# Storing the weight matrices slab by slab in DRAM

**Profiler page.** How to read it: one execution, slowest core, us unless ns; L and a number is a source line. 1 busy time by engine, 2 the same in 40 slices (tenths; PEclk the granted TensorE clock), 3 DMA queues, 4 the chain that set the end, 5 groups by cost and what they waited for, 6 DMA issues and landing times.

```text
span 1760.9 us, 33110 instructions; the slowest of 8 cores (1748.1 to 1760.9 us)
## 1 busy us (share of the span) xinstructions
PE 1670.9 (95%) x13836; PEld 1186.3 (67%) x13836; DVE 513.5 (29%) x940; ACT 518.5 (29%) x977; POOL 153.5 (9%) x112
## 2 busy tenths in 40 slices
PE   2699999998998979999999999999999999999998
PEld 2587676676664544456666666666666689999997
DVE  3408826567563443432111111111111100000015
ACT  3527537676664765111010010010100101101012
POOL 1000210112222000001010100101010000000000
PEclk9899999999999999989999999999999999999999
DMA  9866556676879934329756659585766466666665
GB/s 217 195 102 133 92 73 96 124 120 124 158 152 194 236 78 112 138 99 137 97 64 81 73 72 132 59 94 60 85 70 75 48 111 94 91 90 91 91 115 195
DMA packets 268048, 196.72 MB, mean 112 GB/s; under 512 B 5211, under 2 KB 256603, under 8 KB 263567
## 3 DMA queue, kind: packets, MB, share of 16 engines
q0 software_dynamic: 210304, 111.15, 52.1%
q1 hardware_dynamic: 57309, 82.41, 15.2%
q10 hardware_dynamic: 288, 1.05, 0.1%
HBM read 271.11 MB, written 27.91 MB: 170 GB/s over the span
## 4 chain that ended last, share of the span: by engine, by line
PE 88%; DMA 4%; DVE 2%; ACT 2%; issue 1%; SPq 1%; POOL 0%; ACTq 0%; DVEq 0%; POOLq 0%
PE PS L634 50%; PE PS L1319 17%; PE PS L1179 6%; PE PS L522 3%; PE PS L554 3%; DMA arena<-w_in 2%; PE PS L717 2%; PE PS L1004 1%; SPq L978 1%; PE PS L1341 1%; PE PS L463 1%; DMA arena<-xall 1%; DMA arena<-arena 1%; PE PS L878 0%; PE PS L1204 0%
## 5 line engine op out<-in xcount | busy, mean ns | idle before, releaser
L634 PE MATMUL PS<-arena 128*128 128x344 bf16 (+4 forms) x6144 | 923.6, 311 | 10.8 <-DVE arena L961 10.0
L634 PEld LDWEIGHTS PS<-arena 128*128 128x128 bf16 x6144 | 596.9, 98 | 317.2 <-issue 13.7
L1319 PE MATMUL PS<-arena 128*128 128x256 bf16 x2816 | 309.0, 273 | 0.0
L1319 PEld LDWEIGHTS PS<-arena 128*128 128x128 bf16 x2816 | 274.9, 98 | 31.8
L1275 DVE TENSOR_TENSOR arena<-PS,arena 128x352 bf16<-128x352 f32 (+1 forms) x132 | 68.6, 520 | 544.5 <-PE PS L634 539.2
L1273 ACT ACTIVATE arena<-PS 128x352 f32<-128x352 f32 (+1 forms) x132 | 60.7, 460 | 554.4 <-PE PS L634 554.4
L1179 PE MATMUL PS<-arena 128*128 128x512 bf16 x512 | 115.0, 384 | 2.0 <-ACT arena L1029 1.7
L1328 ACT ACTIVATE arena<-arena 128x256 bf16<-128x256 f32 x64 | 26.7, 417 | 287.6 <-DVE arena L1326 287.6
L1326 DVE TENSOR_TENSOR arena<-PS,arena 128x256 f32<-128x256 f32 x64 | 27.2, 425 | 257.0 <-PE PS L1319 249.4
L1179 PEld LDWEIGHTS PS<-arena 128*128 128x128 bf16 x512 | 50.3, 99 | 62.5 <-issue 5.8
L345 POOL DMA_DIRECT2D arena<-w_gate x22 | 25.1, 1143 | 707.4 <-PE PS L634 492.8
(11 more groups left out here) (155 smaller groups left out, 1124.8 us busy)
## 6 DMA issues: line engine op xcount, KB each, us to landing
arena<-w_in POOLq DMA_DIRECT2D x32, 1024.0 KB, 12.3
arena<-xall SPq DMA_DIRECT2D x24, 1024.0 KB, 9.8
arena<-w_gate POOLq DMA_DIRECT2D x22, 1024.0 KB, 14.0
arena<-w_up POOLq DMA_DIRECT2D x22, 1024.0 KB, 16.9
arena<-w_down POOLq DMA_DIRECT2D x8, 2816.0 KB, 25.7
arena<-arena SPq DMA_DIRECT2D x128, 65.8 KB, 5.3
arena<-sh SPq DMA_DIRECT2D x16, 512.0 KB, 4.5
shn<-arena SPq DMA_DIRECT2D x16, 512.0 KB, 5.4
```

What stands on the lines that cost most here:

```text
L634: ins = e.matmul(ps(b)[:, 0:n], wv[:, k, m * 128:(m + 1) * 128], src3[:, k, c0:c0 + n], start=(k == 0), stop=(k == 15))
L1319: ins = e.matmul(ps(b)[:, 0:256], hm3[:, k, ti * 128:ti * 128 + 128], wv[:, k, :], start=(k == 0), stop=(k == NFF - 1))
```

**Old kernel.**

| what | value |
|---|---|
| median time | 1762.72 us (three runs, 1761.05 to 1763.18) |
| profiled execution: time, span of the slowest core | 1762.6 us, 1760.9 us |
| PE / PEld busy | 1670.9 / 1186.3 us |
| DVE / ACT / POOL busy | 513.5 / 518.5 / 153.5 us |
| PE idle until the first 77 us are over, longest waits | 15.3 us for a DVE result, 14.1 us for w_in, 10.4 us for a DVE result |
| DMA share, 0 to 30, 30 to 60, 60 to 90 us | 0.96, 1.10, 0.70 |
| DMA packets | 268048, 256603 of them under 2 KB |

**Computes.**

```python
z = rmsnorm(h) @ w_in                                # (2048 x 6144)
q, f, i, og, ga, gb = split(z)                       # six pieces of 1024 columns
fgate = lb + (1 - lb) * sigmoid(f)                   # group A: gated linear recurrence
S_t = diag(fgate_t) S_{t-1} + (1 - fgate_t) i_t^T ;  o_t = S_t^T silu(q_t)
o_a = rms_per_head(o) * hgrn_g * silu(og)
u = ga * sigmoid(gb)                                 # group B: convolution
o_b = silu(groupnorm(causal_depthwise_conv31(u)))
h = h + concat(o_a, o_b) @ w_out                     # (2048 x 2048)
hf = rmsnorm(h)
h = h + (silu(hf @ w_gate) * (hf @ w_up)) @ w_down   # 5632 wide
y = rmsnorm(h)
```

**Patch.** The host stores every weight matrix as a list of slabs: for each slab and each partition, the 16 (w_down: 44) row pieces that this partition gets lie one behind the other. A slab of w_in, w_gate or w_up is then 16 KB per partition in one piece (8 KB after the cast), of w_out 32 KB, of w_down 44 KB, where it was 16 or 44 pieces of 1 or 2 KB. The kernel's transfers take the slab as it lies. What lands in SBUF, the number of transfers and the order on the engines stay.

```diff
-    w_in = dt("w_in", [D, 6144], F32, kind="ExternalInput").ap()
-    w_out = dt("w_out", [D, D], F32, kind="ExternalInput").ap()
...
+    w_in = dt("w_in", [24, 128, 4096], F32, kind="ExternalInput").ap()
+    w_out = dt("w_out", [4, 128, 8192], F32, kind="ExternalInput").ap()
+    w_gate = dt("w_gate", [NFF // 2, 128, 4096], F32, kind="ExternalInput").ap()
+    w_up = dt("w_up", [NFF // 2, 128, 4096], F32, kind="ExternalInput").ap()
+    w_down = dt("w_down", [8, 128, NFF * 256], F32, kind="ExternalInput").ap()
...
-    w_in_v = w_in.rearrange("(k p) n -> p k n", p=128)
...
-            wbop.append(dma("pool", w3(wb[i], 256), w_in_v[:, :, c0:c0 + 256], wr=[wb[i].r], key="wb%d" % i,
+            wbop.append(dma("pool", wb[i].b, w_in[c0 // 256], wr=[wb[i].r], key="wb%d" % i,
                             nb=2.1e6))
...
-            dma("pool", w3(wo[i], 512), w_out_v[:, :, i * 512:(i + 1) * 512], wr=[wo[i].r], key="wo%d" % i, nb=4.2e6)
+            dma("pool", wo[i].b, w_out[i], wr=[wo[i].r], key="wo%d" % i, nb=4.2e6)
...
-            dma("pool", w3(wD[i], 256), view[:, :, c0:c0 + 256], wr=[wD[i].r], key="wD%d" % i, nb=2.1e6)
+            dma("pool", wD[i].b, view[c0 // 256], wr=[wD[i].r], key="wD%d" % i, nb=2.1e6)
...
-            dma("pool", w3(w, 256), w_down_v[:, :, cb * 256:(cb + 1) * 256], wr=[w.r], key="wE%d" % (cb % 2), nb=5.8e6)
+            dma("pool", w.b, w_down[cb], wr=[w.r], key="wE%d" % (cb % 2), nb=5.8e6)
...
+    def slabs(w, n):
+        w = np.asarray(w, f32)[0]
+        k, m = w.shape[0] // 128, w.shape[1] // n
+        return np.ascontiguousarray(w.reshape(k, 128, m, n).transpose(2, 1, 0, 3).reshape(m, 128, k * n))
+
+    w_in0 = slabs(w_in, 256)
+    w_out0 = slabs(w_out, 512)
...
```

**Outcome.** Run time went up by 2.1%.

The kernel after takes 1799.34 us (median of four runs, 1798.41 to 1801.37) against 1762.56 us before (median of four): a ratio of 1.0212, 95% interval 1.0194 to 1.0229. The forecast was 1752 us, about 10 us less than before; the kernel is 37 us slower.

The account below looks back on a forecast made before the run. TensorE was taken to set the pace over most of the span, with transfers deciding only the first 77 us and the convolution's shifted copies. A 10 to 12 us start gain against a 2 us copy charge gave 1752 us, range 1738 to 1769.

Parts of the forecast that it names:

- The price of the bytes: Weight queue: a 1.05 MB slab would cost about 6.8 us of the engines instead of 8.65, by the other queues' rate.
- The gain at the start: First 77 us, up to the V products: cheaper bytes and earlier slabs together gain 10 to 12 us, carried on afterwards.
- 7 us from cheaper bytes: Start chain: four weight slabs at the lower price save 7 us before the chain reaches 60 us.
- 3 to 6 us from order: Start: weight queue gets more of each engine, first two slabs land and gated activation tiles issue earlier; 3 to 6 us.
- the first tiles come later for it: Start: the first activation tiles land later because the weight queue gets more of each engine; no size given.
- The charge for the copies, 2 us: Convolution: shifted copies share engines with w_out and first gate slabs; behind large pieces they lose 2 us.
- strongest way to the other side: Convolution: small copies queue behind w_out's large pieces, 10 to 15 us at two shifts, 1775 us; slower by over 0.2%: 0.18.

**Why the prediction was wrong.**

**Main cause.** The weights' large pieces held up the transfers in small pieces beside them. In the convolution TensorE's wait for the shifted copies (16 SBUF-to-SBUF copies of 66 KB a channel group, on SyncE's queue) grew from 9.9 to 42.6 us, medians of eight cores, and this is 33 of the 37 us lost: one line of the kernel, which had waited 10.0 us on the slowest core, waited 45.6. It is w_out above all: with w_out alone back in rows (pieces of 2 KB) the wait was 14.4 us, with w_out alone in slabs (32 KB) it was 41.4 us and the kernel 1.9% slower than before. And it is the size of the pieces, not their place: with every slab stored together but a gap of 64 bytes behind each 1 or 2 KB the wait was 9.2 us and the kernel 0.2% faster than before.

**The price of the bytes: right.** The prediction took it that a weight slab of 1.05 MB would cost about 6.8 us of the 16 DMA engines where it cost 8.65. It cost 6.05, a little less still. But a cheap transfer is worth something only where it ends a wait last, and after the first 77 us TensorE had no long wait for a weight.

**The gain at the start, 10 to 12 us: wrong.** The prediction summed 7 us from cheaper bytes and 3 to 6 us from order, up to the V products, TensorE's first long run of matmuls. For the second it let the first weight slabs land earlier, the activation tiles that are gated by them be issued earlier, and set "the first tiles come later for it" against that without a number. The slabs did come earlier: the first was there at 16 us instead of 31. The tiles paid for it. The normalisation of each tile (ACT, start us, us, and the idle time before it) in the kernel before:

```profile
9.88 1.91 ACT L443 ACTIVATE arena<-arena 128x2048 bf16<-128x2048 f32 x1 [3.09 <-DMA arena<-xall]
14.57 1.91 ACT L443 ACTIVATE arena<-arena 128x2048 bf16<-128x2048 f32 x1 [0.82 <-DMA arena<-xall]
19.08 1.91 ACT L443 ACTIVATE arena<-arena 128x2048 bf16<-128x2048 f32 x1 [1.92 <-DMA arena<-xall]
```

and in the kernel after:

```profile
16.39 1.91 ACT L438 ACTIVATE arena<-arena 128x2048 bf16<-128x2048 f32 x1 [10.53 <-DMA arena<-xall]
26.53 1.91 ACT L438 ACTIVATE arena<-arena 128x2048 bf16<-128x2048 f32 x1 [6.27 <-DMA arena<-xall]
36.19 1.91 ACT L438 ACTIVATE arena<-arena 128x2048 bf16<-128x2048 f32 x1 [7.07 <-DMA arena<-xall]
45.37 1.91 ACT L438 ACTIVATE arena<-arena 128x2048 bf16<-128x2048 f32 x1 [6.32 <-DMA arena<-xall]
```

A tile every 9 to 10 us instead of every 4.5: weights that TensorE couldn't use yet were moved ahead of the tiles that it needed. Behind the four tiles in the same queue stood the constants (landed at 46.6 us, 18.6 us after their issue before, 42.4 now), and VectorE, which works in a fixed order, stopped at a cast of them although the next tile was there; with that cast moved back the V products began 3 us earlier. In all they began at 77.8 us against 75.4 before, medians of eight cores: a loss of 2.4 us where 10 to 12 of gain were summed.

**The charge for the copies, 2 us: wrong, and the costly step.** The prediction let the shifted copies share the DMA engines with w_out, looked up the copies that stood on the chain before, took the last ones, and charged 2 us in all. The last ones are nearly alone (one feed-forward slab beside them) and cost 7.10 us after, 7.94 before. The copies that were about to suffer stood on the chain as well, with 6.05 us from 567 us on, and TensorE waited 10.0 us for them, right where w_out needed 42.6 us to land and the DMA engines were full (a busy share of 1.2). The prediction named this very thing as its strongest way to the other side, but gave it 10 to 15 us at two places; it was 33 us at one. What it missed is how far such a wait can go: until the queued weights are through. On all eight cores of the kernel after, the copies were free 1 to 3 us after the last w_out slab had landed, between 605 and 611 us; before, they were free 46 to 51 us ahead of it. An output of 512 KB in 512-byte pieces, ahead of the copies on the same queue, was held up as well on six of the eight cores, 42.4 us instead of 13.3 on the slowest; but it isn't needed for the loss, since with w_out alone in slabs it landed in 12.2 us and the copies still cost 41.4.

**How a piece delays its neighbours.** The runs show that the wait grows with the piece ahead, 14.4, 33.4 and 42.6 us with w_out in 2, 8 and 32 KB, at the same bytes queued. With 2 KB pieces the copies were free 30 to 39 us before the last of w_out landed, with 8 KB 13 to 15 us before, with 32 KB 1 to 3 us after: the larger the piece, the less gets through beside it. That each DMA engine takes turns between its queues, so that a small piece waits for a large one each time, fits this but was not seen itself. The Trainium skill, page "DMA: Bandwidth & Descriptors", section "Queues, rings and completion order", says that an engine goes round robin over the queues and switches only between packets. The case agrees with that in its direction, with 13.3 us growing to 42.4 for one unchanged output, but shows no turn by itself. The wait isn't in proportion to the piece, so more is at work than one turn for one piece.

**Left open.** With w_out's large pieces issued only after the copies of channel group 3, the kernel took 1782.6 us: the wait fell to 18.2 us there, and 11.5 us came up at the copies of group 4, beside which w_out then stood. Whether some place in this stretch would be free was not tried. Nor is it known why weights stored by slabs, but with small pieces, let the V products begin 4.8 us earlier than rows of the whole matrix; only that the weight queue's share falls from 52.1% to 50.0%.

**What to carry to other kernels.**

A cheaper transfer is a stronger neighbour: before making pieces larger, list which small transfers run beside it, and who waits for those, above all where the DMA share is already near 1. Look at every wait that such a transfer ends, not only at the one that is on the chain today. If a layout helps, its place in DRAM and the size of its pieces can be had apart: a gap of a few floats keeps the pieces small.

**What the hardware did that was not expected.**

- Issuing one small copy took SyncE 28.18 us on the slowest core where it takes 0.58 as a rule, with the DMA engines full; all later issues stood behind it. On the six cores where the output of 512 KB was still under way the longest issue took 13.7 to 29.2 us; on the two where it had landed, 4.7 and 4.9 us, and there the copies themselves took longer to land, 26 and 27 us at the median against 10.0 on the slowest core.
- A queue that needs fewer engine microseconds (35.7% of the span instead of 52.1%) delayed the other queue more, not less: TensorE's wait for copies grew from 9.9 to 42.6 us.
- Pieces of 1 KB (w_out 2 KB) from slabs that lie together were a little cheaper than the same pieces from rows 8 to 24 KB apart: the weight queue took 50.0% of a span of 1755.3 us, against 52.1% of 1760.9 us.
